# Cutting 1056 columns over three PSUM banks as 272 + 512 + 272 instead of three times 352

## The chip, the cores and the metric

The kernel runs on one core of a Trainium2 chip, in one launch. The metric is the device time of that launch in microseconds (us); lower is better. It was timed three times: 2106.73, 2107.96 and 2108.14 us, median 2107.96 us.

## The reference

One inference step of a small streaming encoder with two layers, for a prompt of 1024 frames and a sample of 32 frames that share the weights. In short:

```python
x = x + mixer(rmsnorm(x))     # layer 0: conv module and gated spatial mixing; layer 1: gated short convolution
x = x + (silu(conv3(g)) * up) @ w_down      # g, up = split(rmsnorm(x) @ w_up); every layer
y = rmsnorm(x)                              # at the end
```

Model width is 1024, the hidden width of the second line is 2816. All is in fp32. The convolution states and the normalised rows of the spatial mixer are outputs too.

## The kernel before, in words

Everything is held transposed: features on the 128 partitions, the 1024 + 32 = 1056 frames (`COLS`) as columns. `x` is eight tiles of 128 x 1056. A product in fp32 precision is made of three TensorE matmuls (`split_product`, lines 659 to 661): high part of the weights with the high part of the activations, high with low, low with high. Each matmul has its own weight load of 128 columns.

There are two kinds of matrix products.

- The *pairs* (functions `first_pair`, `pair`, `group`, `block_product`) work with half tiles of 528 columns, as two matmuls of 264 columns in two PSUM banks. The change doesn't touch them.
- The *tiles of three banks* work with all 1056 columns of one output tile, cut by `CUTS` into three pieces, one in each of three PSUM banks. There are two sets: set 0 is banks 0 to 2, set 1 is banks 3 to 5. For each of the input tiles k (8 in an input projection, `up_part`; 2 or 4 in an output projection, `down_tile`), PE goes through the pieces c = 0, 1, 2 and makes three matmuls for each. I call the three matmuls of one piece and one k a triple, and the nine of one k a k-step. An output tile with two k-steps is 18 matmuls.

Such tiles are 16 input tiles of the first mixer (8 k-steps each) and its 16 half output tiles (4 each), the outputs of the hidden layers (8 output tiles for each block of two k-steps), and the output of the second mixer. When a tile is done PE signals `tile_done`, an engine takes it out of PSUM and signals back, and PE goes on meanwhile with the tile in the other set. It comes back to a set only after a wait (`banks_free`, `down_banks_free`). The last output projection, at the end of the program, has cuts of its own (400, 400, 256) and isn't touched.

Three piles of columns of 352 end in different banks and are not adjacent, so a reader takes such a tile out in two instructions: one over the first two banks (704 columns, a strided view) and one over the third (352). On VectorE (DVE) that is `add_down` (lines 1761 and 1762, adds the tile to `x`), `times_r` (1730 and 1731) and a product of the spatial mixer (1927 and 1928); on ScalarE (ACT) the first tile (1363 and 1364) and four tiles `v` (1381 and 1383), which PE turns with nine transposes (745, 747) as soon as ACT has copied them.

The order on each engine is the order in which the code is written; there is no scheduler. Small results (sums of squares, spread statistics) are put into columns of a bank that the tile leaves free: with 352 columns these are columns 354 and up.

Of the kernel before, what the change touches and what calls it, by code (L numbers as in the profile page):

```python
# [29 lines left out]
ALU = mybir.AluOpType  # L30
ACT = mybir.ActivationFunctionType
# [4 lines left out]
DEC = 32  # L36
# [5 lines left out]
KD = D // P  # L42
SAMPLE = SEQ
COLS = SEQ + DEC
CUTS = (0, 352, 704, COLS)
CH = CUTS[1]
REST = COLS - CUTS[2]
GAP = 2
GAP_COLS = COLS + GAP
ROW_TILES = 9  # L50
# [8 lines left out]
AO_SAMPLE = SEQ + HA  # L59
# [68 lines left out]
ROW_REST = COLS - 8 * P  # L128
# [169 lines left out]
def build(nc, x_in, slabs, consts_in, mix_in, bs_in, lnv_in, y_out, a_state, c_state, f_state, v_out):  # L298
    with ExitStack() as ctx:
# [24 lines left out]
        r_rows, _ = place("r_rows", COLS)  # L324
# [42 lines left out]
        psum = ctx.enter_context(nc.psum_tensor("psum", [P, 8, 512], F32))  # L367
# [5 lines left out]
        x_t = x[:].rearrange("p (m n) -> p m n", m=KD)  # L373
# [11 lines left out]
        def chunk(c):  # L385
            return slice(CUTS[c], CUTS[c + 1])

# [8 lines left out]
        at = GW + GAP_COLS  # L396
# [26 lines left out]
        tmp = [work[:, i * COLS:(i + 1) * COLS] for i in range(2)]  # L423
# [8 lines left out]
        at = ROW_TILES * AW  # L432
# [52 lines left out]
        def two(ap):  # L485
            return ap.rearrange("p (c n) -> p c n", c=2)

        def neighbours(p, unit):
            at = UNITS[p].index(unit)
            return UNITS[p][at - 1], (UNITS[p] + [None])[at + 1]  # L490
# [15 lines left out]
        tile_evacuated = sem("tile_evacuated")  # L506
# [28 lines left out]
        v_evacuated = sem("v_evacuated")  # L535
# [120 lines left out]
        def _(pe):  # L656
# [7 lines left out]
                return slice(slab.start + i * P, slab.start + (i + 1) * P)  # L664

            def bank(pset, c):
                return psum[:, 3 * pset + c, 0:CUTS[c + 1] - CUTS[c]]

            def up_part(pset, slab, ks):
                last = None  # L670
# [30 lines left out]
            def rms_stats(out, tiles=range(ROW_TILES)):  # L701

                for t in tiles:
                    n = P if t < 8 else ROW_REST
                    last = nc.tensor.matmul(out[0:n, t:t + 1], sumsq[:, t * P:t * P + n], one[:],  # L705
                                            start=True, stop=True)
                if t == ROW_TILES - 1:
                    last.then_inc(stats_ready, 1)

            def rms_spread(p, rest):  # L710

                pe.wait_ge(r_col_ready, p + 1)
                for t in range(ROW_TILES):
                    n = P if t < 8 else ROW_REST
                    out = psum[:, 6 + t // 4, (t % 4) * P:(t % 4 + 1) * P] if t < 8 else rest
                    last = nc.tensor.transpose(out, r_col[0:n, t:t + 1].to_broadcast([n, P]), ident[0:n, 0:n])  # L716
                last.then_inc(r_spread, 1)

            def first_jobs():

                pe.wait_ge(first_half_ready, 1)
                for k in range(KD):
                    if k == 4:
                        slab_ready(0)
                    pe.wait_ge(xg_ready, k + 1)
                    last = up_part(0, plain_ring(0), [k])
                last.then_inc(tile_done, 1)
                pe.wait_ge(first_half_ready, 2)
                up_part(1, plain_ring(1), range(0, 4))
                slab_ready(1)  # L730
                up_part(1, plain_ring(1), range(4, 6))
                pe.wait_ge(tile_evacuated, evacuated(0))
                pe.wait_ge(squares_summed, DVE_SUMS)
                rms_stats(psum[:, 0, CH + 2:CH + 2 + ROW_TILES])
                up_part(1, plain_ring(1), range(6, KD)).then_inc(tile_done, 1)
                rms_spread(0, psum[:, 3, CH + 30:CH + 30 + ROW_REST])

            def turn_v(c):

# [44 lines left out]
            def spread_ln(n, col, job):  # L784


                b0 = 3 * ((job - 1) % 2)
                pe.wait_ge(tile_evacuated, evacuated(job - 1))
                if n == 0:
                    pe.wait_ge(neg_mean_ready, 2)  # L790
                    pe.wait_ge(row_stats, 2 * ROW_TILES)
                else:
                    pe.wait_ge(ln_copied, 1)
                for t in range(ROW_TILES):
                    k = P if t < 8 else DEC
                    out = psum[:, 6 + t // 4, (t % 4) * P:(t % 4 + 1) * P] if t < 8 else \
                        psum[:, b0, CH + 2:CH + 2 + DEC]
                    last = nc.tensor.transpose(out, col[0:k, t:t + 1].to_broadcast([k, P]), ident[0:k, 0:k])  # L798
                last.then_inc(ln_spread, 1)

# [467 lines left out]
        def _(act):  # L1268
# [82 lines left out]
            for m in range(KD):  # L1351
# [4 lines left out]
                if m >= KD - 2:  # L1356
# [3 lines left out]
            first_squares(*range(2, KD))  # L1360
            act.wait_ge(tile_done, 1)
            act.wait_ge(early_sum, 1)
            nc.scalar.activation(tmp[0][:, 0:CUTS[2]].rearrange("p (c n) -> p c n", c=2), psum[:, 0:2, 0:CH], ACT.Copy)
            nc.scalar.activation(tmp[0][:, chunk(2)], psum[:, 2, 0:REST], ACT.Copy).then_inc(tile_evacuated, 1)
            hi(2)
            act.wait_ge(r_spread, 1)
            nc.scalar.activation(r_rows[:, 0:1024], psum[:, 6:8, :].rearrange("p a b -> p (a b)"),
                                 ACT.Copy).then_inc(r_ready, 1)
            nc.scalar.activation(r_rows[:, 1024:COLS], psum[:, 3, CH + 30:CH + 30 + ROW_REST],
                                 ACT.Copy).then_inc(r_ready, 1)  # L1370

            def v_out_of_psum(c):

                job = JOB_V[c]
                act.wait_ge(tile_done, job + 1)
                if c == 0:
                    act.wait_ge(glu_written, 16)
                if c >= 2:
                    act.wait_ge(tile_done, JOB_VT[c - 2] + 1)
                b = 3 * (job % 2)  # L1380
                nc.scalar.activation(tmp[c % 2][:, 0:CUTS[2]].rearrange("p (c n) -> p c n", c=2),
                                     psum[:, b:b + 2, 0:CH], ACT.Copy)
                nc.scalar.activation(tmp[c % 2][:, chunk(2)], psum[:, b + 2, 0:REST],
                                     ACT.Copy).then_inc(v_evacuated, 1)

            def v_rows_out_of_psum(c):
                job = JOB_VT[c]
# [45 lines left out]
            def ln_out_of_psum(n, b0):  # L1433

                dst = tap_prod[n]
                act.wait_ge(ln_spread, n + 1)
                nc.scalar.activation(dst[:, 0:SEQ], psum[:, 6:8, :].rearrange("p a b -> p (a b)"), ACT.Copy)
                nc.scalar.activation(dst[:, AO_SAMPLE:AO_SAMPLE + DEC], psum[:, b0, CH + 2:CH + 2 + DEC],
                                     ACT.Copy).then_inc(ln_copied, 1)

            ln_out_of_psum(0, 0)
# [273 lines left out]

        @block.vector
        def _(dve):
            def wide_banks(pset):
                return psum[:, 3 * pset:3 * pset + 2, 0:CH]

            def rest_bank(pset, at=0, end=REST):
                return psum[:, 3 * pset + 2, at:end]

            def wide(ap):
                return ap[:, 0:CUTS[2]].rearrange("p (c n) -> p c n", c=2)

            def times_r(done, pset, out):

                dve.wait_ge(tile_done, done)
                dve.tensor_tensor(wide(out), wide_banks(pset), wide(r_rows), ALU.mult)  # L1730
                dve.tensor_tensor(out[:, chunk(2)], rest_bank(pset), r_rows[:, chunk(2)],
                                  ALU.mult).then_inc(tile_evacuated, 1)

            def late_squares(k, p, m, parts=square, cols=slice(0, COLS)):

# [18 lines left out]
            def add_down(done, before, pset, m, loaded=None):  # L1754

                if loaded is not None:
                    dve.wait_ge(x_loaded[m], loaded)
                dve.wait_ge(tile_done, done)

                dve.wait_ge(tile_evacuated, before)  # L1760
                dve.tensor_tensor(wide(x_t[:, m, :]), wide_banks(pset), wide(x_t[:, m, :]), ALU.add)  # L1761
                dve.tensor_tensor(x_t[:, m, chunk(2)], rest_bank(pset), x_t[:, m, chunk(2)],
                                  ALU.add).then_inc(tile_evacuated, 1)

            def ab_add(job, m):
                add_down(job + 1, evacuated(job - 1), job % 2, m, loaded=32)
# [4 lines left out]
            def mean_square(p, sums):  # L1771
                dve.wait_ge(stats_ready, p + 1)
                dve.tensor_scalar(mean_sq[:, 0:8], sums[:, 0:8], 1.0 / D, EPS, ALU.mult, ALU.add)
                dve.tensor_scalar(mean_sq[0:ROW_REST, 8:9], sums[0:ROW_REST, 8:9], 1.0 / D, EPS, ALU.mult,
                                  ALU.add).then_inc(mean_sq_ready, 1)
# [35 lines left out]
            for c in range(4):  # L1811
                dve.memset(a_in[c][:, 0:HA], 0.0).then_inc(glu_written, 1)
            dve.wait_ge(pad_cleared, 1)
            mean_square(0, psum[:, 0, CH + 2:CH + 2 + ROW_TILES])

            def ab_times_r(job, out):
                times_r(job + 1, job % 2, out)
# [104 lines left out]
            def gated_b(c):  # L1922

                job = JOB_S[c] + 1
                dve.wait_ge(tile_done, job + 1)
                dve.wait_ge(mix_times_r, c + 1)
                dve.tensor_tensor(wide(tmp[0]), wide_banks(job % 2), wide(tmp[1]), ALU.mult)
                dve.tensor_tensor(tmp[0][:, chunk(2)], rest_bank(job % 2), tmp[1][:, chunk(2)],
                                  ALU.mult).then_inc(tile_evacuated, 1)

            def b_low(c):
                dve.wait_ge(act_hi_ready, c + 1)
# [635 lines left out]
```

## Time and profile before

| what | value |
|---|---|
| median of three timed runs | 2107.96 us |
| profiled execution, span from first to last instruction | 2104.3 us |
| around the span (median less span) | 3.66 us |
| PE busy | 2088.9 us, 99% of the span |
| DVE busy | 1528.3 us, 73% |
| POOL busy | 960.8 us, 46% |
| ACT busy | 743.6 us, 35% |
| mean granted TensorE clock | 0.998 of full speed |

How to read it: busy time of PE counts an instruction as busy until its result has drained, so matmuls overlap in the record and a busy PE says only that there was always one under way. What a matmul costs in a stream is read from the distance of the starts, not from its duration.

### The profile page before, as it was taken

What the parts mean: (1) busy time and instruction counts of PE and PEld (TensorE: products, weight loads), DVE (VectorE), ACT (ScalarE), POOL (GpSimd) and SP (SyncE); (2) the same over time, 40 slices, a digit from 0 to 9 for tenths busy, and PEclk for the clock granted to TensorE, in tenths of its full rate; (3) what the DMA queues carried; (4) which work ended last, traced back from release to release, by engine and by line L of the source; (5) the groups of instructions that cost most, each with busy time, mean ns of one, the idle gap of its engine ahead of it and who ended that gap; (6) DMA issues with size and microseconds to landing.
All of it is one profiled execution on the core that took longest, in us unless ns stands there. A gap on an engine that the chain in (4) does not pass through costs nothing.

```text
span 2104.3 us, 36430 instructions
## 1 busy us (share of the span) xinstructions
PE 2088.9 (99%) x15402; PEld 2079.5 (99%) x15402; DVE 1528.3 (73%) x1863; ACT 743.6 (35%) x1143; POOL 960.8 (46%) x601
## 2 busy tenths in 40 slices
PE   9999999999999999999999999999999999999998
PEld 9999999999999999999999999999999999999997
DVE  6999679867666666666997677798666666766667
ACT  6564255332222232223633222453322233222234
POOL 4756435543434434434465344445344344444444
PEclk9999999999999999999999999999999999999999
DMA  4101311111111111111111111111111111011112
GB/s 166 51 31 42 125 61 41 61 43 40 61 41 61 53 49 41 52 51 51 51 41 61 41 61 41 51 51 52 47 43 51 51 61 51 31 61 41 61 43 83
DMA packets 34322, 115.38 MB, mean 55 GB/s; under 512 B 3888, under 2 KB 7472, under 8 KB 34160
## 3 DMA queue, kind: packets, MB, share of 16 engines
q1 hardware_dynamic: 34016, 112.52, 15.9%
q8 instruction: 122, 2.00, 0.4%
q10 hardware_dynamic: 144, 0.54, 0.1%
q14 instruction: 40, 0.33, 0.1%
HBM read 108.42 MB, written 4.62 MB: 54 GB/s over the span
## 4 chain that ended last, share of the span: by engine, by line
PE 98%; POOL 0%; ACT 0%; DMA 0%; DVE 0%; issue 0%; SPq 0%; POOLq 0%; DVEq 0%
PE psum L659 32%; PE psum L661 32%; PE psum L660 32%; PE psum L760 1%; DMA x<-x_t 0%; PE psum L705 0%; PE psum L780 0%; PE psum L716 0%; POOL x L1254 0%; SPq L590 0%; DVE work L1790 0%; POOL w_lo L1106 0%; PE psum L798 0%; ACT xs_hi L1298 0%; POOL w_lo L1211 0%
## 5 line engine op out<-in xcount | busy, mean ns | idle before, releaser
L659 PE MATMUL psum<-xs_hi,w_hi 128*128 128x264 f32 (+2 forms) x3784 | 1101.5, 291 | 2.8 <-DVE xs_lo L1750 0.6
L661 PE MATMUL psum<-xs_hi,w_lo 128*128 128x264 f32 (+2 forms) x3784 | 1100.1, 291 | 0.0
L660 PE MATMUL psum<-xs_lo,w_hi 128*128 128x264 f32 (+2 forms) x3784 | 1096.6, 290 | 0.0
L1106 POOL TENSOR_TENSOR w_lo<-raw,w_hi 128x512 fp32r<-128x512 f32 (+1 forms) x412 | 665.6, 1628 | 824.8 <-ACT w_hi L1293 740.0
L659 PEld LDWEIGHTS psum<-xs_hi,w_hi 128*128 128x128 f32 x3784 | 712.0, 188 | 5.4 <-issue 1.5
L661 PEld LDWEIGHTS psum<-xs_hi,w_lo 128*128 128x128 f32 x3784 | 711.4, 188 | 0.0
L660 PEld LDWEIGHTS psum<-xs_lo,w_hi 128*128 128x128 f32 x3784 | 711.4, 188 | 0.0
L659 PE MATMUL psum<-act_hi,w_hi 128*128 128x352 f32 x1200 | 388.5, 324 | 0.1
L661 PE MATMUL psum<-act_hi,w_lo 128*128 128x352 f32 x1200 | 388.2, 324 | 0.0
L660 PE MATMUL psum<-act_lo,w_hi 128*128 128x352 f32 x1200 | 385.5, 321 | 0.0
L1293 ACT ACTIVATE w_hi<-raw 128x512 fp32r<-128x512 f32 x383 | 234.0, 625 | 289.8 <-PE psum L661 269.0
L1761 DVE TENSOR_TENSOR x<-psum,x 128x704 f32<-128x704 f32 x200 | 177.9, 889 | 145.4 <-PE psum L661 143.2
L660 PEld LDWEIGHTS psum<-act_lo,w_hi 128*128 128x128 f32 x1200 | 227.4, 190 | 0.0
L659 PEld LDWEIGHTS psum<-act_hi,w_hi 128*128 128x128 f32 x1200 | 225.0, 188 | 1.1 <-issue 0.7
L661 PEld LDWEIGHTS psum<-act_hi,w_lo 128*128 128x128 f32 x1200 | 224.9, 187 | 0.0
L1790 DVE SCALAR_TENSOR_TENSOR work<-work,const 128x1058 f32<-128x1058 f32 x104 | 165.7, 1594 | 2.3
L1113 POOL TENSOR_TENSOR w_lo<-raw,w_hi 128x512 fp32r<-128x512 f32 x44 | 67.0, 1522 | 164.5 <-ACT w_hi L1280 164.5
L1556 ACT ACTIVATE work<-work 128x1024 f32<-128x1024 f32 x42 | 44.6, 1063 | 196.9 <-DVE work L1790 196.9
L1280 ACT ACTIVATE w_hi<-raw 128x1024 fp32r<-128x1024 f32 x52 | 55.1, 1059 | 160.5 <-PE psum L661 160.5
L1548 ACT ACTIVATE act_hi<-work 128x1056 fp32r<-128x1056 f32 x40 | 43.3, 1082 | 189.1 <-PE psum L661 189.1
L2280 DVE TENSOR_TENSOR work<-psum,work 128x528 f32<-128x528 f32 x53 | 37.4, 706 | 96.6 <-PE psum L661 96.6
L2285 DVE TENSOR_TENSOR work<-psum,work 128x528 f32<-128x528 f32 x53 | 37.5, 707 | 90.9 <-PE psum L661 90.7
(229 smaller groups left out, 1943.8 us busy)
## 6 DMA issues: line engine op xcount, KB each, us to landing
raw<-slabs SPq DMA_DIRECT2D x186, 512.0 KB, 3.2
x<-x_t SPq DMA_DIRECT2D x15, 528.0 KB, 6.5
y_t<-x SPq DMA_DIRECT2D x6, 400.0 KB, 3.0
raw<-slabs SPq DMA_DIRECT2D x4, 256.0 KB, 8.1
y_t<-x SPq DMA_DIRECT2D x1, 600.0 KB, 3.0
x<-x_t ACTq DMA_DIRECT2D x1, 528.0 KB, 4.9
x<-mix SPq DMA_DIRECT2D x1, 512.0 KB, 3.2
y_t<-x SPq DMA_DIRECT2D x1, 512.0 KB, 3.8
```

What stands on the lines that cost most here:

```text
L659: nc.tensor.matmul(out, w_hi[:, w], hi, start=start, stop=False, skip_group_check=reopen)
L660: nc.tensor.matmul(out, w_hi[:, w], lo, start=False, stop=False, skip_group_check=reopen)
L661: return nc.tensor.matmul(out, w_lo[:, w], hi, start=False, stop=stop, skip_group_check=reopen)
L1106: nc.gpsimd.tensor_tensor(w_lo[:, slab], src, w_hi[:, slab].bitcast(F32), ALU.subtract).then_inc(weights_ready, 1)
L1113: nc.gpsimd.tensor_tensor(w_lo[:, a], src[:, 0:ENTRY], w_hi[:, a].bitcast(F32), ALU.subtract)
L1280: nc.scalar.activation(w_hi[:, ring(p, unit, i)], raw_at(n), ACT.Copy).then_inc(weights_hi, 1)
L1293: nc.scalar.activation(w_hi[:, ring(p, unit, i)], entry(p, b, q, i), ACT.Copy).then_inc(weights_hi, 1)
L1548: nc.scalar.activation(ah[slot], prod[q], ACT.Copy).then_inc(act_hi_ready, 1)
L1556: nc.scalar.activation(f[:, 0:SEQ], conv_out[:, 0:SEQ], ACT.Silu)
L1761: dve.tensor_tensor(wide(x_t[:, m, :]), wide_banks(pset), wide(x_t[:, m, :]), ALU.add)
L1790: dve.scalar_tensor_tensor(out, conv_in[:, k:k + GAP_COLS], cst(w_name, w_at + k), out, ALU.mult, ALU.add).then_inc(conv_tap, 1)
L2285: dve.tensor_tensor(two(half(up, 0)), halves_of(Z_BANK), two(half(up, 0)), ALU.add).then_inc(tile_evacuated, 1)
```

## The change

`CUTS` becomes (0, 272, 784, 1056). The first piece goes to the last 272 columns of the first bank (it starts at column `EDGE` = 240), the second fills the middle bank, the third takes the first 272 columns of the third bank. The 1056 columns thus lie in one stretch across three banks, and each reader takes them with one instruction. The small results move to columns 0 and up of banks whose tile doesn't use them.

```diff
-CUTS = (0, 352, 704, COLS)
-CH = CUTS[1]
-REST = COLS - CUTS[2]
+CUTS = (0, 272, 784, COLS)
+EDGE = 512 - CUTS[1]
...
+        def tile_banks(pset):
+
+            three = psum[:, 3 * pset:3 * pset + 3, :].rearrange("p a b -> p (a b)")
+            return three[:, EDGE:EDGE + COLS]
...
             def bank(pset, c):
-                return psum[:, 3 * pset + c, 0:CUTS[c + 1] - CUTS[c]]
+                first = EDGE if c == 0 else 0
+                return psum[:, 3 * pset + c, first:first + CUTS[c + 1] - CUTS[c]]
...
-                rms_stats(psum[:, 0, CH + 2:CH + 2 + ROW_TILES])
+                rms_stats(psum[:, 0, 0:ROW_TILES])
                 up_part(1, plain_ring(1), range(6, KD)).then_inc(tile_done, 1)
-                rms_spread(0, psum[:, 3, CH + 30:CH + 30 + ROW_REST])
+                rms_spread(0, psum[:, 3, 0:ROW_REST])
...
-                nc.scalar.activation(tmp[c % 2][:, 0:CUTS[2]].rearrange("p (c n) -> p c n", c=2),
-                                     psum[:, b:b + 2, 0:CH], ACT.Copy)
-                nc.scalar.activation(tmp[c % 2][:, chunk(2)], psum[:, b + 2, 0:REST],
-                                     ACT.Copy).then_inc(v_evacuated, 1)
+                nc.scalar.activation(tmp[c % 2], tile_banks(job % 2), ACT.Copy).then_inc(v_evacuated, 1)
...
-                dve.tensor_tensor(wide(x_t[:, m, :]), wide_banks(pset), wide(x_t[:, m, :]), ALU.add)
-                dve.tensor_tensor(x_t[:, m, chunk(2)], rest_bank(pset), x_t[:, m, chunk(2)],
-                                  ALU.add).then_inc(tile_evacuated, 1)
+                dve.tensor_tensor(x_t[:, m, :], tile_banks(pset), x_t[:, m, :], ALU.add).then_inc(tile_evacuated, 1)
```

The other readers change in the same way. PE has the same number of matmuls in the same order with other widths. In an output projection with two k-steps PE's rows before are these (`act_hi` and `act_lo` are the halves of the activations, `w_hi` and `w_lo` those of the weights):

```order
L659 MATMUL psum<-act_hi,w_hi 128x352
L660 MATMUL psum<-act_lo,w_hi 128x352
L661 MATMUL psum<-act_hi,w_lo 128x352
L659 MATMUL psum<-act_hi,w_hi 128x352
L660 MATMUL psum<-act_lo,w_hi 128x352
L661 MATMUL psum<-act_hi,w_lo 128x352
L659 MATMUL psum<-act_hi,w_hi 128x352
L660 MATMUL psum<-act_lo,w_hi 128x352
L661 MATMUL psum<-act_hi,w_lo 128x352
```

At the same place after the change one k-step on PE reads:

```order
L663 MATMUL psum<-act_hi,w_hi 128x272
L664 MATMUL psum<-act_lo,w_hi 128x272
L665 MATMUL psum<-act_hi,w_lo 128x272
L663 MATMUL psum<-act_hi,w_hi 128x512
L664 MATMUL psum<-act_lo,w_hi 128x512
L665 MATMUL psum<-act_hi,w_lo 128x512
L663 MATMUL psum<-act_hi,w_hi 128x272
L664 MATMUL psum<-act_lo,w_hi 128x272
L665 MATMUL psum<-act_hi,w_lo 128x272
```

Three triples of 352 became one of 272, one of 512 and one of 272, and nothing else moved. On DVE, in the same output projection, before (`work` holds the convolution of the next block, `x` the sum that the tiles are added to):

```order
L1786 TENSOR_SCALAR work<-work,const 128x1058
L1761 TENSOR_TENSOR x<-psum,x 128x704
L1762 TENSOR_TENSOR x<-psum,x 128x352
L1790 SCALAR_TENSOR_TENSOR work<-work,const 128x1058
L1761 TENSOR_TENSOR x<-psum,x 128x704
L1762 TENSOR_TENSOR x<-psum,x 128x352
L1790 SCALAR_TENSOR_TENSOR work<-work,const 128x1058
```

And DVE there after the change:

```order
L1773 TENSOR_SCALAR work<-work,const 128x1058
L1750 TENSOR_TENSOR x<-psum,x 128x1056
L1777 SCALAR_TENSOR_TENSOR work<-work,const 128x1058
L1750 TENSOR_TENSOR x<-psum,x 128x1056
L1777 SCALAR_TENSOR_TENSOR work<-work,const 128x1058
```

Each pair of reads is one read; the work between them stands where it stood.

## Rows read from the trace of the kernel before

**Rows 1.** The page: busy time, share of the span and instructions of each engine.
```profile
PE 2088.9 (99%) x15402; PEld 2079.5 (99%) x15402; DVE 1528.3 (73%) x1863; ACT 743.6 (35%) x1143; POOL 960.8 (46%) x601
```

**Rows 2.** The page: the chain that ended last, by engine.
```profile
PE 98%; POOL 0%; ACT 0%; DMA 0%; DVE 0%; issue 0%; SPq 0%; POOLq 0%; DVEq 0%
```

**Rows 3.** Groups of PE by shape: count, busy us, mean ns of one, idle before.
```profile
L659 PE MATMUL psum<-act_hi,w_hi 128*128 128x352 f32 x1200 | 388.5, 324 | 0.1
...
L659 PE MATMUL psum<-xs_hi,w_hi 128*128 128x352 f32 x576 | 187.3, 325 | 2.8 <-DVE xs_lo L1750 0.6 <-DVE xs_lo L1794 0.6 <-POOL w_lo L1106 0.6
```

**Rows 4.** Timeline of PE, two stretches of 352: start us, duration us, instruction.
```profile
36.80 0.40 PE L659 MATMUL psum<-xs_hi,w_hi 128*128 128x352 f32 x1 [0.57 <-POOL w_lo L1106]
...
105.52 1.03 PE L745 MATMUL psum<-ident,work 128*128 128x128 f32 x8
...
261.39 0.43 PE L659 MATMUL psum<-xs_hi,w_hi 128*128 128x352 f32 x1
...
321.70 0.28 PE L659 MATMUL psum<-xs_hi,w_hi 128*128 128x264 f32 x1
```

**Rows 5.** Timeline of PE, an output projection and the pairs behind it.
```profile
538.07 0.32 PE L659 MATMUL psum<-act_hi,w_hi 128*128 128x352 f32 x1
...
561.27 0.28 PE L659 MATMUL psum<-xs_hi,w_hi 128*128 128x264 f32 x1
...
602.15 0.32 PE L659 MATMUL psum<-act_hi,w_hi 128*128 128x352 f32 x1
```

**Rows 6.** Timeline of PE, the last projection, whose pieces are 400 and 256 wide.
```profile
2067.18 0.34 PE L659 MATMUL psum<-xs_hi,w_hi 128*128 128x400 f32 x1
...
2079.18 0.34 PE L1048 MATMUL psum<-one,r_rows 128*100 128x1 f32 x3
...
2085.76 0.28 PE L659 MATMUL psum<-xs_hi,w_hi 128*128 128x256 f32 x1
...
2089.96 0.25 PE L1048 MATMUL psum<-one,r_rows 128*100 128x1 f32 x2
```

**Rows 7.** Groups of the weight loads: count, busy us, mean ns of one, idle before.
```profile
L660 PEld LDWEIGHTS psum<-act_lo,w_hi 128*128 128x128 f32 x1200 | 227.4, 190 | 0.0
```

**Rows 8.** Timeline of DVE beside the projection of rows 5.
```profile
541.17 0.89 DVE L1761 TENSOR_TENSOR x<-psum,x 128x704 f32<-128x704 f32 x1 [0.98 <-PE psum L661]
541.98 0.52 DVE L1762 TENSOR_TENSOR x<-psum,x 128x352 f32<-128x352 f32 x1
542.41 1.31 DVE L1790 SCALAR_TENSOR_TENSOR work<-work,const 128x1058 f32<-128x1058 f32 x1
544.07 0.89 DVE L1761 TENSOR_TENSOR x<-psum,x 128x704 f32<-128x704 f32 x1 [0.35 <-PE psum L661]
```

**Rows 9.** Groups of DVE that read PSUM, by shape.
```profile
L1761 DVE TENSOR_TENSOR x<-psum,x 128x704 f32<-128x704 f32 x200 | 177.9, 889 | 145.4 <-PE psum L661 143.2 <-issue 1.9
L1762 DVE TENSOR_TENSOR x<-psum,x 128x352 f32<-128x352 f32 x200 | 102.8, 514 | 0.0
```

**Rows 10.** Timeline of ACT at the first tile `v` but one.
```profile
105.72 0.76 ACT L1381 ACTIVATE work<-psum 128x704 f32<-128x704 f32 x1 [1.49 <-PE psum L661]
106.37 0.46 ACT L1383 ACTIVATE work<-psum 128x352 f32<-128x352 f32 x1
106.72 1.06 ACT L1274 ACTIVATE w_hi<-raw 128x1024 fp32r<-128x1024 f32 x1
107.66 1.03 ACT L1390 ACTIVATE x<-psum 128x1024 f32<-128x1024 f32 x1
```

**Rows 11.** Timeline of PE at the same place.
```profile
106.88 0.43 PE L659 MATMUL psum<-xs_hi,w_hi 128*128 128x352 f32 x1 [0.22 <-ACT work L1383]
```

**Rows 12.** Waits of PE: who, for whom, us in total, times, longest.
```profile
PE psum L814 <- POOL ident L1100: 1.7, 1, 1.7
PE psum L1060 <- POOL r_col L1245: 1.1, 1, 1.1
PE psum L1048 <- DVE r_rows L2420: 0.8, 1, 0.8
PE psum L659 <- DVE xs_lo L1750: 0.6, 1, 0.6
PE psum L659 <- DVE xs_lo L1794: 0.6, 1, 0.6
PE psum L659 <- POOL w_lo L1106: 0.6, 1, 0.6
PE psum L659 <- ACT work L1383: 0.4, 2, 0.2
PE psum L745 <- ACT work L1383: 0.3, 1, 0.3
```

More of the change, by code:

```diff
@@ L796, in spread_ln @@
                     out = psum[:, 6 + t // 4, (t % 4) * P:(t % 4 + 1) * P] if t < 8 else \
-                        psum[:, b0, CH + 2:CH + 2 + DEC]
+                        psum[:, b0, 0:DEC]
                     last = nc.tensor.transpose(out, col[0:k, t:t + 1].to_broadcast([k, P]), ident[0:k, 0:k])
@@ L1362, in _ @@
             act.wait_ge(early_sum, 1)
-            nc.scalar.activation(tmp[0][:, 0:CUTS[2]].rearrange("p (c n) -> p c n", c=2), psum[:, 0:2, 0:CH], ACT.Copy)
-            nc.scalar.activation(tmp[0][:, chunk(2)], psum[:, 2, 0:REST], ACT.Copy).then_inc(tile_evacuated, 1)
+            nc.scalar.activation(tmp[0], tile_banks(0), ACT.Copy).then_inc(tile_evacuated, 1)
             hi(2)
@@ L1368, in _ @@
                                  ACT.Copy).then_inc(r_ready, 1)
-            nc.scalar.activation(r_rows[:, 1024:COLS], psum[:, 3, CH + 30:CH + 30 + ROW_REST],
+            nc.scalar.activation(r_rows[:, 1024:COLS], psum[:, 3, 0:ROW_REST],
                                  ACT.Copy).then_inc(r_ready, 1)
@@ L1379, in v_out_of_psum @@
                     act.wait_ge(tile_done, JOB_VT[c - 2] + 1)
-                b = 3 * (job % 2)
-                nc.scalar.activation(tmp[c % 2][:, 0:CUTS[2]].rearrange("p (c n) -> p c n", c=2),
-                                     psum[:, b:b + 2, 0:CH], ACT.Copy)
-                nc.scalar.activation(tmp[c % 2][:, chunk(2)], psum[:, b + 2, 0:REST],
-                                     ACT.Copy).then_inc(v_evacuated, 1)
+                nc.scalar.activation(tmp[c % 2], tile_banks(job % 2), ACT.Copy).then_inc(v_evacuated, 1)
             def v_rows_out_of_psum(c):
@@ L1437, in ln_out_of_psum @@
                 nc.scalar.activation(dst[:, 0:SEQ], psum[:, 6:8, :].rearrange("p a b -> p (a b)"), ACT.Copy)
-                nc.scalar.activation(dst[:, AO_SAMPLE:AO_SAMPLE + DEC], psum[:, b0, CH + 2:CH + 2 + DEC],
+                nc.scalar.activation(dst[:, AO_SAMPLE:AO_SAMPLE + DEC], psum[:, b0, 0:DEC],
                                      ACT.Copy).then_inc(ln_copied, 1)
@@ L1717, in _ @@
         def _(dve):
[L1718 to L1725, printed above, removed]
             def times_r(done, pset, out):
                 dve.wait_ge(tile_done, done)
-                dve.tensor_tensor(wide(out), wide_banks(pset), wide(r_rows), ALU.mult)
-                dve.tensor_tensor(out[:, chunk(2)], rest_bank(pset), r_rows[:, chunk(2)],
-                                  ALU.mult).then_inc(tile_evacuated, 1)
+                dve.tensor_tensor(out, tile_banks(pset), r_rows[:], ALU.mult).then_inc(tile_evacuated, 1)
             def late_squares(k, p, m, parts=square, cols=slice(0, COLS)):
@@ L1813, in _ @@
             dve.wait_ge(pad_cleared, 1)
-            mean_square(0, psum[:, 0, CH + 2:CH + 2 + ROW_TILES])
+            mean_square(0, psum[:, 0, 0:ROW_TILES])
             def ab_times_r(job, out):
@@ L1926, in gated_b @@
                 dve.wait_ge(mix_times_r, c + 1)
-                dve.tensor_tensor(wide(tmp[0]), wide_banks(job % 2), wide(tmp[1]), ALU.mult)
-                dve.tensor_tensor(tmp[0][:, chunk(2)], rest_bank(job % 2), tmp[1][:, chunk(2)],
-                                  ALU.mult).then_inc(tile_evacuated, 1)
+                dve.tensor_tensor(tmp[0], tile_banks(job % 2), tmp[1], ALU.mult).then_inc(tile_evacuated, 1)
             def b_low(c):
```

## Prediction

> **What bounds the kernel now.** I read the page from the top. The busy line gives PE 2088.9 of 2104.3 us, with DVE at 73% and ACT at 35% [rows 1]; the chain that ended last lies 98% on PE and on no other engine for even one per cent [rows 2]. The waits of PE come next: all those listed add up to 6.1 us, half of them at the very start and end of the program, and the two that name a reader changed here (ACT's line 1383) are 0.4 and 0.3 us [rows 12]. So the time is the sum of PE's instructions. An edit that shortens a read on DVE or ACT can give back no more than the waits that such a read ends, while an edit that changes the cost of 5328 matmuls acts at once. The question is therefore what 272 and 512 columns cost on PE against 352.
>
> Durations don't answer it: a matmul of 352 columns is busy for 324 ns [rows 3], but in a stream starts lie much closer, since they overlap. I take distances of starts over long stretches without gaps, with the number of matmuls in them counted from the code.
> - 352 columns, output projection: from 538.07 to 561.27 us there are 8 tiles x 2 k-steps x 9 = 144 matmuls [rows 5]: 23.20 / 144 = 161.1 ns each.
> - 352 columns, input projection: from 36.80 to 105.52 us there are 6 tiles x 72 = 432 [rows 4]: 68.72 / 432 = 159.1 ns, a start after a wait included. The first mixer's output tiles, from 261.39 to 321.70 us with 10.5 tiles x 36 = 378 [rows 4], give 159.6 ns.
> - 264 columns: from 561.27 to 602.15 us there are two pairs of 7 x 24, so 336 [rows 5]: 40.88 / 336 = 121.7 ns.
> - 400 columns: from 2067.18 to 2079.18 us there are 11 tiles x 6 = 66 [rows 6]: 181.8 ns.
> - 256 columns: from 2085.76 to 2089.96 us there are 36 [rows 6]: 116.7 ns.
>
> Two things are to be seen. Cost goes almost in proportion to the columns: between 256 and 400 it is (181.8 - 116.7) / 144 = 0.452 ns a column, and the line through both has only 1 ns left at zero columns. And the same width has two levels, 159.1 and 161.1, in stretches that read other operands.
>
> **The change part by part.**
>
> *PE.* The number of matmuls and of weight loads stays. There are 1200 + 576 = 1776 of each of the three lines [rows 3], so 1776 triples of pieces (one of c = 0, one of c = 1, one of c = 2, per line and k-step). Each had 3 x 352 columns and now has 272 + 512 + 272, the same 1056. If cost is a straight line in columns, whatever its slope and its fixed part, the sum doesn't change. What can change it is a bend of that line between 400 and 512, which no row shows. So I bound it.
>   - Before: 3024 matmuls of the output projections with two k-steps (21 of them, 144 each) at 161.1 and the other 2304 at about 159.3, between 159.1 and 159.6, give 487.2 + 367.0 = 854.2 us, or 481.0 ns for three pieces.
>   - 272: 8 columns over 264 at 0.45 gives 125.3; 16 over 256 gives 123.9; middle 124.6.
>   - 512: on from 400 by 112 columns. The flattest slope that rows give is from 161.1 at 352 to 181.8 at 400, 0.431 a column: 230.1. The steepest is from 159.1 at 352, 0.473: 234.8. The slope from 256 to 400, over the longest base, gives 232.4; from 264, 0.442, gives 231.3. Middle 231.8.
>   - Three pieces after: 2 x 124.6 + 231.8 = 481.0 ns, against 481.0. From below 2 x 123.9 + 230.1 = 477.9, from above 2 x 125.3 + 234.8 = 485.4. Times 1776: 0 us, with ends at -5.5 and +7.8 us. I take the middle, because it goes by the longest base.
>
> Every nanosecond on a 512-column matmul is 1.8 us of the program; that is why the range can't be small.
>
> *DVE.* 211 reads (200 of `add_down`, 7 of `times_r`, 4 in the spatial mixer) lose one instruction each. A pair takes from 541.17 to 541.98 + 0.52 = 542.50 us, 1.33 us [rows 8]: the two overlap, so the sum of their durations, 1.40, overstates it. One read of 1056: from 889 at 704 and 514 at 352 [rows 9] the slope is 1.065 ns a column, so 889 + 375 = 1264 ns. That frees 0.07 us a read, about 14 us of DVE in all. It stands beside PE: DVE waited 143.2 us for PE just before these reads [rows 9], and a tile of 18 matmuls lasts 2.90 us, in which DVE has one read and about one other instruction of 1.31 us [rows 8]. The gain goes into that wait. If a read over bank borders were slower than the pair, the same slack of 0.35 to 0.98 us a tile [rows 8] covers it; the cost reaches PE only beyond that. Price: 0.
>
> *ACT.* Five tiles are read by ACT, and at three of the `v` tiles PE does wait for the end of the read [rows 11, 12]. The pair lasts from 105.72 to 106.83 us, 1.11 us; a read of 1024 columns takes 1.03 us [rows 10], so 1056 is about 1.06. PE gains 0.05 us four times, about 0.2 us. From above: all 0.7 us of waits on line 1383 go [rows 12]; from below 0 or a little less, if the copy is slower. I take 0.2, since the 1024-column row lies nearest.
>
> *Small results* go to other columns of banks under the same waits as before; the instructions are the same. Price: 0. No DMA and no queue changes.
>
> *Sum.* On the span: 0 - 0.2 us, 2104.1. The three timed runs lie 3.66 us above the profiled span at their median, 2107.96; with the same distance the forecast is **2107.7 us**.
>
> **The rivals.**
>
> *Faster: the dear level of 352 goes away.* Output projections with two k-steps run at 161.1 and input projections at 159.1 for the same shape [rows 4, 5], so 2 ns of each dear matmul are not columns but how its operands fall. Other start addresses (piece 1 starts 272 columns into a row, not 352) may end that. Price: 3024 x 2.0 ns = 6.0 us, time 2101.7. For it: there is a cheaper level, and the stretch at the dear one holds most of the matmuls. Against it: 264 columns, at 121.7, lie above the line of 256 and 400 too (120.3), so it is not special to 352, and cheap stretches may become dear in turn.
>
> *Slower: a matmul of a whole bank costs more than its columns.* The step from 264 to the cheap 352 is 0.425 ns a column, from there to 400 it is 0.473; if that bend goes on at 0.52, 512 costs 181.8 + 58.2 = 240.0, three pieces 2 x 125.1 + 240.0 = 490.2 (272 is 8 columns at 0.425 above 264), +9.2 ns, so +16.3 us: 2124. It decides from 512 at about 234.2 ns (481.0 + 2.4 - 2 x 124.6) on, where it passes what a measurement can tell. For it: the two steps. Against: by the dear 352 the steps are 0.448 and 0.431 and there is no bend. A milder form, the upper bound above, gives 2115.5.
>
> *Much faster: wide matmuls overlap.* If a matmul of a whole bank hid part of its stream behind its neighbours, 512 would start its successor earlier than 400 does now, at 181.8 ns or less; three pieces would be 431 and the time about 89 us less, 2019. Against: every row from 256 to 400 rises with the columns. The Trainium skill, "TensorE: Matmul & The Clock Gate", section "Back-to-back issue gap", has a rule of this kind: about 131 ns a matmul sustained at 512 columns, for streams of weight load and matmul. By it the sum would be some 180 us less. The trace of this kernel disagrees at 400 columns, which already take 181.8 ns.
>
> *The weight load becomes the bound of the narrow pieces.* A weight load is busy 190 ns [rows 7], longer than a 272-column matmul's share of 125. If it set the pace, 272 would cost 190 and three pieces 612: +232 us. Against: 256 and 264 columns, narrower still, run at 116.7 and 121.7 with the same loads [rows 5, 6].
>
> **How the numbers follow.** About 0.2% (4.2 us) is what a measurement of this kernel can tell from no change. Chances: the straight line, with what small shifts of level bring, 0.50, within 2103.7 to 2112.2; the dear level gone wholly or more, 0.28; a bend at 512 or cheap stretches turning dear, 0.20; wide overlap and the load bound 0.01 each. Faster is thus 0.29, same 0.50, slower 0.21. The forecast is the straight line's 2107.7. For 8 in 10 I go down to 2100 (the lower bound of PE, -5.5, and 2 us of level more) and up to 2115.5 (the upper bound, +7.8).
>
> **What would show it.** Starts of the matmuls in an output projection: 272 near 124.6 ns, 512 near 231.8, and 144 matmuls of a block again in 23.1 to 23.3 us. PE still 98% of the chain. DVE busy lower by the shorter sum of durations, 211 x 0.14 = 29 us, with its wait for PE longer by about 14 us. PE's wait on ACT's `v` read 0.1 to 0.2 us smaller. I am wrong if 512 is off the 230.1 to 234.8 band, or if PE waits at a tile's end where it didn't before.

## The result, and the profile after

The changed kernel takes 2111.26 us (median of 15 runs, 2110.52 to 2112.35) against 2106.87 us for the kernel before in the same rounds (15 runs, 2105.92 to 2109.42): ratio 1.0018, 95% interval [1.0011, 1.0025], so 4.4 us slower, more than noise. The forecast was 2107.7 us, no change; 2111.26 lies inside its range of 2100 to 2115.5 us. The profiled spans are 2104.3 and 2109.7 us, a difference of 5.4 us: the profiled execution before was a quick one, as 27 timed runs of that kernel span 2104.4 to 2107.0 us, median 2105.4.

The page after, busy line and chain by engine, against [rows 1, 2]:

```profile
PE 2094.5 (99%) x15402; PEld 2007.3 (95%) x15402; DVE 1522.3 (72%) x1652; ACT 742.5 (35%) x1138; POOL 960.1 (46%) x601
...
PE 94%; DVE 2%; POOL 1%; issue 1%; ACT 1%; DMA 0%; SPq 0%; POOLq 0%; ACTq 0%; DVEq 0%
```

PE is busy 5.6 us longer with as many instructions, and DVE and POOL have come into the chain. Busy time doesn't tell where the loss lies, since matmuls overlap in it; the distances of starts do. The stretches of [rows 4, 5] on PE's timeline after (start us, duration us, instruction):

```profile
37.00 0.36 PE L663 MATMUL psum<-xs_hi,w_hi 128*128 128x272 f32 x1 [0.54 <-POOL w_lo L1111]
...
106.84 0.27 PE L750 MATMUL psum<-ident,work 128*128 128x128 f32 x1
...
263.81 0.39 PE L663 MATMUL psum<-xs_hi,w_hi 128*128 128x272 f32 x1
...
325.17 0.36 PE L663 MATMUL psum<-xs_hi,w_hi 128*128 128x264 f32 x1 [0.39 <-POOL w_lo L1111]
...
541.43 0.29 PE L663 MATMUL psum<-act_hi,w_hi 128*128 128x272 f32 x1
...
564.66 0.29 PE L663 MATMUL psum<-xs_hi,w_hi 128*128 128x264 f32 x1
...
605.54 0.29 PE L663 MATMUL psum<-act_hi,w_hi 128*128 128x272 f32 x1
```

- Input projection, 432 matmuls: 106.84 - 37.00 = 69.84 us, before 68.72: 161.7 ns a matmul, before 159.1. It lost 1.1 us.
- From the first product of the input projection to the first of the mixer's output tiles: 263.81 - 37.00 = 226.81 us, before 224.59: 2.2 us lost, the 1.1 above among them.
- The mixer's output tiles, 378 matmuls: 325.17 - 263.81 = 61.36 us, before 60.31: 1.05 us lost, half of it a new wait at the end of the row 325.17.
- Output projection with two k-steps, 144 matmuls: 23.23 us, before 23.20. The pairs behind it: 40.88 us, as before. Times 21 projections this is only 0.6 us.

So this part of the loss isn't where most of the matmuls are (the 21 projections) but where the 352-column matmuls had been cheap. The second part stands in the waits of PE after, against [rows 12]:

```profile
PE psum L663 <- POOL w_lo L1111: 2.3, 4, 0.7
PE psum L819 <- POOL ident L1105: 1.7, 1, 1.7
...
PE psum L663 <- ACT work L1384: 0.3, 2, 0.2
PE psum L750 <- ACT work L1384: 0.3, 1, 0.3
```

PE waited once for POOL's `w_lo` before (0.6 us, at the start); now four times. The three new ones all stand ahead of a *first pair*, at 325, 1039 and 1384 us; counted from one start to the next, where the row's idle time leaves out 0.16 us, they delay PE by 0.55, 0.84 and 0.86 us. Together: 2.2 + 0.5 + 0.6 + 0.55 + 0.84 + 0.86 = 5.6 us, and 0.2 before 37.00 us, against 5.4 in the spans. The 0.4 us between them stands behind the first pairs: each of the three waits costs another 0.07 us at the next matmul, and the transposes of `r_col` behind each of the three pairs (line 716, now 721) win back 0.23, 0.19 and 0.20 us. At the first, PE started them 0.34 us after the last matmul before (344.06 and 344.40 us), and 0.12 us after it now (347.60 and 347.72).

### The profile page after: what moved, and what is told of

Read it like the earlier page. It is cut to its first block, busy times and chain, and to the rows that moved or that the text cites. A ratio compares the mean times of both kernels' runs of the same rounds, so it can differ in the third digit from the quotient of the medians.

```text
span 2109.7 us, 36214 instructions
## 1 busy us (share of the span) xinstructions
PE 2094.5 (99%) x15402; PEld 2007.3 (95%) x15402; DVE 1522.3 (72%) x1652; ACT 742.5 (35%) x1138; POOL 960.1 (46%) x601
## 4 chain that ended last, share of the span: by engine, by line
PE 94%; DVE 2%; POOL 1%; issue 1%; ACT 1%; DMA 0%; SPq 0%; POOLq 0%; ACTq 0%; DVEq 0%
PE psum L663 31%; PE psum L665 31%; PE psum L664 31%; POOL w_lo L1111 1%; PE psum L765 1%; DVE xs_lo L2030 1%; DVE xs_lo L1781 1%; DMA x<-x_t 0%; DVE x L1750 0%; DVE work L2068 0%; PE psum L710 0%; PE psum L785 0%; DVE work L2070 0%; POOL x L1259 0%; ACT work L1477 0%
## 5 line engine op out<-in xcount | busy, mean ns | idle before, releaser
L665 PE MATMUL psum<-act_hi,w_lo 128*128 128x272 f32 (+1 forms) x1200 | 388.6, 324 | 0.0
L663 PE MATMUL psum<-act_hi,w_hi 128*128 128x272 f32 (+1 forms) x1200 | 388.1, 323 | 0.0
L664 PE MATMUL psum<-act_lo,w_hi 128*128 128x272 f32 (+1 forms) x1200 | 387.9, 323 | 0.0
L1750 DVE TENSOR_TENSOR x<-psum,x 128x1056 f32<-128x1056 f32 x200 | 251.2, 1256 | 154.6 <-PE psum L665 152.5
```

Of the source, the lines that this page charges most:

```text
L663: nc.tensor.matmul(out, w_hi[:, w], hi, start=start, stop=False, skip_group_check=reopen)
L664: nc.tensor.matmul(out, w_hi[:, w], lo, start=False, stop=False, skip_group_check=reopen)
L665: return nc.tensor.matmul(out, w_lo[:, w], hi, start=False, stop=stop, skip_group_check=reopen)
L1750: dve.tensor_tensor(x_t[:, m, :], tile_banks(pset), x_t[:, m, :], ALU.add).then_inc(tile_evacuated, 1)
```

## The experiments

The questions: (1) is it the widths on PE or the single read? (2) what sets the cost of a matmul of the same width? For (2) there were three theories: A1, the start addresses of the pieces; A2, that a piece fills a bank; A3, the moment at which a stream of matmuls is entered. I give the cost of a k-step (all its matmuls over the 1056 columns, nine of them with three pieces) as a mean of distances of starts, and leave out the first k-step behind a wait; 161.1 ns in the prediction is 1450 ns a k-step.

### One read alone, cuts of 352

All readers take the three banks as one 3-D view; `CUTS` stay.

```diff
+        def tile_banks(pset):
+            return psum[:, 3 * pset:3 * pset + 3, 0:CH]
...
-                dve.tensor_tensor(wide(x_t[:, m, :]), wide_banks(pset), wide(x_t[:, m, :]), ALU.add)
-                dve.tensor_tensor(x_t[:, m, chunk(2)], rest_bank(pset), x_t[:, m, chunk(2)],
+                dve.tensor_tensor(three(x_t[:, m, :]), tile_banks(pset), three(x_t[:, m, :]),
...
```

> The cuts of before (three times 352), but each tile is read by one instruction over three banks (a view of 3 x 352). Theory A (the widths on PE cost the 4 us, the single read costs nothing): within 0.1% of the kernel before, 2106 to 2108 us, input projections again at about 159.1 ns a matmul, output projections with two k-steps at 161.1. Rival B (the single read moves DVE and ACT so that PE waits later): about 4 us slower than before, as the changed kernel is, with input projections at 159.1 ns but more waiting of PE.

Measured: 2108.61 us against 2107.45, ratio 1.0006 [0.9998, 1.0015]. The k-steps are those of before, but for one input projection of two tiles (1450 ns for 1440) and the first few k-steps of the mixer's output tiles. PE's waits for `w_lo` in its trace:

```profile
PE psum L665 <- POOL w_lo L1112: 2.9, 4, 0.8
```

The three new waits come with the single read alone. Their price is 2.1 us of span (2106.4 against 2104.3) and 1.2 us of the time, whose interval just takes in no change.

### New cuts alone, two reads

`CUTS` as in the change, but each tile is read in 784 and 272 columns.

```diff
-                dve.tensor_tensor(x_t[:, m, :], tile_banks(pset), x_t[:, m, :], ALU.add).then_inc(tile_evacuated, 1)
+                dve.tensor_tensor(x_t[:, m, 0:CUTS[2]], tile_banks(pset)[:, 0:CUTS[2]], x_t[:, m, 0:CUTS[2]], ALU.add)
+                dve.tensor_tensor(x_t[:, m, chunk(2)], tile_banks(pset)[:, chunk(2)], x_t[:, m, chunk(2)],
...
```

> The cuts 272, 512, 272 with two reads for each tile (784 and 272 columns), so only PE differs from before. Theory A: the whole loss is there, 2110 to 2112 us, k-steps of 1449 and 1457 ns in turn in the input projections. Rival B: no loss, 2106 to 2108 us.

Measured: 2111.12 us, ratio 1.0016 [1.0008, 1.0025]. The widths alone bring most of the loss. The k-steps are 1449 and 1457 ns in turn in the input projections and in the 21 output projections; in the mixer's output tiles they are 1429 to 1455, mean 1445, where the kernel before has 1434. All this is as in the changed kernel. PE's wait for `w_lo` is that of the start alone:

```profile
PE psum L663 <- POOL w_lo L1111: 0.5, 1, 0.5
```

### Other cuts: 256, 512, 288

```diff
-CUTS = (0, 352, 704, COLS)
+CUTS = (0, 256, 768, COLS)
```

The rest as in the change, one read.

> Cuts 256, 512, 288, still one stretch and one read; the pieces start at bytes 0, 1024 and 3072 of a row, multiples of 256, where 272, 512, 272 start at 1088 and 3136, odd multiples of 64. Theory A1 (the start of the stream decides the level): back at 1428 to 1434 ns a k-step in the input projections, as before, or lower, and 2104 to 2108 us. Rival A2 (a matmul that fills a bank costs more whatever its start): k-steps stay at about 1453 ns and the time at 2110 to 2112 us.

Measured: 2107.44 us, ratio 0.9999 [0.9990, 1.0008]. One of the 21 output projections, from its first product to the pair behind it:

```profile
539.66 0.28 PE L663 MATMUL psum<-act_hi,w_hi 128*128 128x256 f32 x1
...
562.71 0.28 PE L663 MATMUL psum<-xs_hi,w_hi 128*128 128x264 f32 x1
```

That is 23.05 us, or 1440 ns a k-step, 10 below before, so a middle piece of a whole bank is not dear in itself. The same cuts take 1440 ns in some input projections and 1457 in others, and 1447 in the mixer's output tiles. Of the single read's waits two are there (0.6 us each, at 1036 and 1381 us). What the output projections gain, 21 x 0.15 = 3.2 us, the other stretches and these waits take.

### Streams of eleven cut lists in one program

The kernel before, with streams of 16 k-steps of each cut list added ahead of an input projection and ahead of an output projection, into free banks; the list of 352 stands first and last.

```diff
+                for cuts in PROBE:
+                    for k in ks:
+                        for c in range(len(cuts) - 1):
+                            split_product(psum[:, bank0 + c % 3, 0:cuts[c + 1] - cuts[c]], tile_at(slab, at(k)), ...
```

> The kernel before, with streams of extra matmuls ahead of the third input projection (16 k-steps of nine for each of twelve lists of cuts, operands of that projection) and ahead of one output projection (16 k-steps each, operands of that one); their results are overwritten. It costs about 2 x 12 x 16 x 1.44 = 550 us, so its time says nothing; the mean k-step of each list is read. Theory A1 (start address): lists whose pieces all start at multiples of 128 bytes (352 three times; 256, 512, 288; 288, 512, 256; 320, 416, 320; 320, 512, 224; 384, 384, 288) at 1430 ns in the first place, lists with a piece at an odd multiple of 64 bytes (272, 512, 272; 336, 384, 336; 272, 272, 512; 512, 272, 272) at 1450 or more. Rival A2 (a full bank): all lists with 512 at 1450, all without at 1430. Rival A3 (a level that a stretch falls into by chance): no order by either.

Three rows of PE give the first list and the second at the second place, two more the last list (the row behind each list is the next list's first):

```profile
816.69 0.32 PE L659 MATMUL psum<-act_hi,w_hi 128*128 128x352 f32 x1
...
839.89 0.28 PE L659 MATMUL psum<-act_hi,w_hi 128*128 128x272 f32 x1
...
863.13 0.28 PE L659 MATMUL psum<-act_hi,w_hi 128*128 128x256 f32 x1
...
1071.98 0.32 PE L659 MATMUL psum<-act_hi,w_hi 128*128 128x352 f32 x1
...
1095.02 0.32 PE L659 MATMUL psum<-act_hi,w_hi 128*128 128x352 f32 x1
```

The same list of 352, with the same operands and banks, takes 23.20 us the first time (1450 a k-step) and 23.04 the last (1440); at the first place, ahead of the input projection, it is at 1440 both times. At the second place 272, 512, 272 takes 23.24. By finer starts: 272/512/272 1453; 256/512/288 1457; 288/512/256 1450; 336/384/336 1443; 320/416/320 1447; 320/512/224 1463; 512/272/272 1443; 272/272/512 1443; 384/384/288 1453; four times 264 1450; each of these is alike at both places. A1 falls: the lists with a start at an odd multiple of 64 bytes, which it put at 1450 or more, lie between 1443 and 1453, those without, which it put at 1430, between 1440 and 1463. A2 falls: lists with a whole bank lie between 1443 and 1463, those without between 1440 and 1453; only a small price of a whole bank stays possible, as no list with one has been seen below 1440. What speaks for A3 is the 352 that depends on what ran ahead. Each other list had the same list ahead of it at both places, so these figures don't rank the lists: 256/512/288, 1457 here, takes 1440 in the experiment above.

### Two reads only for the tile ahead of each first pair

The first experiment, with the old pair of reads for tile 6 where a first pair follows.

```diff
-                add_down(job + 1, evacuated(job - 1), job % 2, m, loaded=32)
+                add_down(job + 1, evacuated(job - 1), job % 2, m, loaded=32, parts=2 if m == 6 else 1)
```

> Three times 352 with one read a tile as in the run e1, except the seventh tile (m = 6) ahead of each first pair, three reads in all, which are two instructions again. Theory C (the single read of that tile ends 70 ns sooner, so DVE's next instruction starts 20 ns ahead of POOL's second half of w_lo in place of 20 ns behind it, POOL takes 2.4 us for 1.3, and PE waits 0.8 to 1.0 us for the weights, three times): POOL's second half is back at about 1.3 us, the three waits are gone, and the time is 2 to 2.7 us under that of e1, at or just under the kernel before, 2106 to 2107.5 us. Rival: the waits come from the single reads in general; they stay, 2108.6 us.

Measured: 2106.79 us, ratio 0.9997 [0.9988, 1.0006]; the three waits are gone. The mechanism stands in the rows of DVE and POOL ahead of the second of the three first pairs; the other two show the same order. The changed kernel, DVE and then POOL:

```profile
1034.91 1.25 DVE L1750 TENSOR_TENSOR x<-psum,x 128x1056 f32<-128x1056 f32 x1
1036.08 1.30 DVE L2030 SCALAR_TENSOR_TENSOR xs_lo<-x,const,xs_hi 128x1056 fp32r<-128x1056 f32 x1
1037.31 2.34 DVE L2057 TENSOR_TENSOR r_rows<-r_rows,work 128x1056 f32<-128x1056 f32 x1
...
1036.10 2.42 POOL L1111 TENSOR_TENSOR w_lo<-raw,w_hi 128x512 fp32r<-128x512 f32 x1
...
1038.78 0.36 PE L663 MATMUL psum<-xs_hi,w_hi 128*128 128x264 f32 x1 [0.68 <-POOL w_lo L1111]
```

The kernel before, at the same place:

```profile
1031.38 0.88 DVE L1761 TENSOR_TENSOR x<-psum,x 128x704 f32<-128x704 f32 x1
1032.18 0.51 DVE L1762 TENSOR_TENSOR x<-psum,x 128x352 f32<-128x352 f32 x1
1032.61 2.38 DVE L2045 SCALAR_TENSOR_TENSOR xs_lo<-x,const,xs_hi 128x1056 fp32r<-128x1056 f32 x1
...
1032.59 1.28 POOL L1106 TENSOR_TENSOR w_lo<-raw,w_hi 128x512 fp32r<-128x512 f32 x1
```

The first experiment, where POOL's two halves of `w_lo` are one row:

```profile
1031.21 4.36 POOL L1112 TENSOR_TENSOR w_lo<-raw,w_hi 128x512 fp32r<-128x512 f32 x2 [2.70 <-ACT w_hi L1299]
```

And this one, where both halves take 1.1 us less and DVE pays instead:

```profile
1033.48 2.36 DVE L2047 SCALAR_TENSOR_TENSOR xs_lo<-x,const,xs_hi 128x1056 fp32r<-128x1056 f32 x1
...
1031.51 3.22 POOL L1112 TENSOR_TENSOR w_lo<-raw,w_hi 128x512 fp32r<-128x512 f32 x2 [2.71 <-ACT w_hi L1299]
```

Before, POOL starts 20 ns ahead of DVE: it takes 1.28 us and DVE 2.38. After, DVE is through with the read 0.06 us sooner (1036.08 - 1034.91 = 1.17 us from its start to the next instruction, before 1032.61 - 1031.38 = 1.23) and starts 20 ns ahead of POOL: it takes 1.30 us and POOL 2.42. Whoever starts second takes about 1.1 us longer. The first pair needs both `xs_lo` and `w_lo`, but `w_lo` sooner. The Trainium skill, "SBUF — State Buffer", section "Who interferes with whom", says that a DVE instruction with two inputs in SBUF contends with a GpSimd instruction that reads SBUF, and that the order of issue decides who is blocked. These rows agree, at a difference of 20 ns.

The trace of this experiment has a second result. In the input projection of [rows 4] PE's instructions are those of before, yet the 432 matmuls take longer:

```profile
37.72 0.43 PE L665 MATMUL psum<-xs_hi,w_hi 128*128 128x352 f32 x1
...
106.94 0.27 PE L751 MATMUL psum<-ident,work 128*128 128x128 f32 x1
```

69.22 us against 68.72 [rows 4]: 1440 ns a k-step for 1430. Before, PE had waited 0.57 us ahead of the first of them; here it came to it without that wait. This too speaks for A3.

### Entries: 21 projections, each entered by other work

In the kernel before, each output projection gets small PE work ahead of it, into a bank that its first product overwrites: nothing, transposes, or matmuls of 1 to 512 columns.

```diff
+                    if m == 0:
+                        pe.wait_ge(act_ready, ACT0[p] + 2 * b + 1)
+                        enter(slab)
```

> The kernel before with another small piece of PE work ahead of each of the 21 output projections with two k-steps, overwritten at once: nothing; one or two transposes of 32 x 32; one of 128; one column; one product of 64, 128, 192, 256, 288, 320, 352, 384, 400, 416, 448, 480 or 512 columns; two of 512; three of 400; three of 272. The 144 matmuls behind have the same shapes and addresses as before. Theory A3 (the level of a stream of 352 is fixed by the moment at which it is entered): the k-steps behind fall on several levels, about 1430, 1440 or 1450 ns, by what was put in. Rival A1 (start addresses and operands fix it): 1450 ns behind every one.

From the second tile's first product to the end of the projection there are 14 k-steps; three of the 21 (no entry, a transpose of 128 columns, a matmul of 128 columns):

```profile
413.06 0.32 PE L659 MATMUL psum<-act_hi,w_hi 128*128 128x352 f32 x1
433.36 0.28 PE L659 MATMUL psum<-xs_hi,w_hi 128*128 128x264 f32 x1
...
605.75 0.32 PE L659 MATMUL psum<-act_hi,w_hi 128*128 128x352 f32 x1
625.77 0.28 PE L659 MATMUL psum<-xs_hi,w_hi 128*128 128x264 f32 x1
...
797.87 0.32 PE L659 MATMUL psum<-act_hi,w_hi 128*128 128x352 f32 x1
818.03 0.28 PE L659 MATMUL psum<-xs_hi,w_hi 128*128 128x264 f32 x1
```

20.30, 20.02 and 20.16 us: 1450, 1430 and 1440 ns a k-step. All 21 fall on these three levels and hold them to the end of the projection. 1430: one transpose of 32 or 128, 64, 192, 288, 384, 480 columns, 3 x 272. 1440: 128, 256, 320, 352, 2 x 512. 1450: nothing, two transposes, one column, 400, 416, 448, 512, 3 x 400. The matmuls of the projection have the same shapes and addresses each time. Every entry stands at another projection here; that it is the entry and not the place which counts, the kernel before and the next but one show, where the same 21 projections run all at 1450 and, behind one kind of entry, all at 1430. With that A3 is shown. What the entry does inside PE no row shows.

### The same entries in the changed kernel

The same edit, on the changed kernel.

> The changed kernel (272, 512, 272, one read) with the 21 entries of the run p2. Theory A4 (these widths have no cheaper level, whatever the entry): 1449 and 1457 ns a k-step behind all of them. Rival (the level is as open as with 352, and the changed kernel merely falls on a dear one each time): k-steps of about 1430 or 1440 ns behind some of them, and the same cuts could be as fast as before with another entry.

Behind every one of the 21 entries the k-steps are 1449 and 1457, mean 1453. Two of them, no entry and a transpose of 128:

```profile
416.46 0.29 PE L663 MATMUL psum<-act_hi,w_hi 128*128 128x272 f32 x1
436.81 0.29 PE L663 MATMUL psum<-xs_hi,w_hi 128*128 128x264 f32 x1
...
609.61 0.29 PE L663 MATMUL psum<-act_hi,w_hi 128*128 128x272 f32 x1
629.96 0.29 PE L663 MATMUL psum<-xs_hi,w_hi 128*128 128x264 f32 x1
```

20.35 us both times. Behind all these entries the new cuts have one level, 3 ns above the dearest of 352. That is the first cause: the 21 projections had stood on 1450 and lose little; the input projections that had stood on 1430 lose 23 ns in each k-step, and the mixer's output tiles 11 (1434 to 1445).

### A faster kernel: one matmul of 192 columns ahead of each projection

```diff
+            def enter(slab):
...
+                nc.tensor.matmul(psum[:, 0, 0:192], w_hi[:, tile_at(slab, 0)], ah[0][:, 0:192], start=True, stop=True)
```

On the kernel before; the product is overwritten.

> The kernel before with one added matmul of 192 columns ahead of each of the 21 output projections with two k-steps (its result is overwritten by the first product). In the run p2 this entry put the stream on 1428 and 1432 ns a k-step, and the block was over 0.209 us sooner in spite of the added work. Theory A3: 21 x 0.209 = 4.4 us faster, 2102.5 to 2103.5 us, ratio 0.998. Rival (another wait takes what PE gains, since the pairs behind start earlier): no change, 2107 us.

Measured: 2104.11 us against 2107.57, ratio 0.9983 [0.9974, 0.9992]. All 21 run at 1430.

```profile
539.22 0.25 PE L991 MATMUL psum<-act_hi,w_hi 128*128 128x192 f32 x1
539.30 0.35 PE L659 MATMUL psum<-act_hi,w_hi 128*128 128x352 f32 x1
562.21 0.28 PE L659 MATMUL psum<-xs_hi,w_hi 128*128 128x264 f32 x1
```

22.91 us for the 144 matmuls against 23.20 [rows 5]; of the 0.29 us gained the entry takes 0.08 back.

### The same without added columns: one matmul split in two

In each projection one or two matmuls of the second k-step are split, 21 ways in the first of these two kernels, 112 + 240 in all 21 in the second.

```diff
+                    parts = ((0, w), (w, CH)) if j < n else ((0, CH),)
+                    for at, end in parts:
+                        nc.tensor.matmul(psum[:, 3 * pset + c, at:end], wt[:, tile_at(slab, i)], ...
```

> The kernel before with no added columns: in the second k-step of each of the 21 output projections the first one or two matmuls are divided in two (16, 32, 64, 80, 96, 112, 128, 144, 160 or 176 columns and the rest; in the last projection 192). Theory A3: a shift of the stream by the cost of the added short matmul, some 20 to 60 ns, puts some of them on 1430 ns and others on 1440 or 1450; the best ones end the projection up to 0.25 us sooner than 23.2 us. Rival: only a gap at the entry changes the level, all stay at 1450 ns.

One matmul split at 64, 112, 128 or 192: 1430; at 80: 1440; at 16, 32, 96, 144, 160 or 176: 1450. Two split at 16, 32, 64, 96, 128 or 176: 1430; at 112, 144 or 160: 1440; at 80: 1450. Again three levels; the whole of a projection is shortest with one split at 112, 128 or 192: 23.09 us from the start of the last matmul ahead of it to its end, 23.33 without.

> The kernel before, where in the second k-step of each of the 21 output projections the first matmul of 352 columns is divided into 112 and 240; no column is added. In the run p3 this one ended the projection after 23.091 us, against 23.327 without it. Theory A3: 21 x 0.236 = 5.0 us faster on PE; the run v0 gave 3.5 of 4.4 us, so 2102.5 to 2104 us. Rival (what other engines wait for eats the gain beyond v0's): 2104 us or more, as v0.

Measured: 2102.88 us against 2107.31, ratio 0.9979 [0.9970, 0.9988], the fastest kernel of the study. Its projection at [rows 5]:

```profile
538.99 0.32 PE L659 MATMUL psum<-act_hi,w_hi 128*128 128x352 f32 x1
...
561.95 0.28 PE L659 MATMUL psum<-xs_hi,w_hi 128*128 128x264 f32 x1
```

22.96 us with the split against 23.20; times 21 that is 5.0 us, of which the time shows 4.4.

## Why the prediction was wrong

**The step that failed** is that of PE: "If cost is a straight line in columns, whatever its slope and its fixed part, the sum doesn't change." The cost of a matmul isn't a function of its columns alone. 352 has three levels, 1430, 1440 and 1450 ns for nine, set by how the stream was entered; 272/512/272 had one in every projection, 1453. A k-step after, by the first row of each of its pieces and of the next k-step:

```profile
544.31 0.29 PE L663 MATMUL psum<-act_hi,w_hi 128*128 128x272 f32 x1
...
544.70 0.40 PE L663 MATMUL psum<-act_hi,w_hi 128*128 128x512 f32 x1
...
545.39 0.28 PE L663 MATMUL psum<-act_hi,w_hi 128*128 128x272 f32 x1
...
545.76 0.29 PE L663 MATMUL psum<-act_hi,w_hi 128*128 128x272 f32 x1
```

Over the 14 k-steps of this projection behind its first tile a matmul of 512 columns takes 232.6 ns, inside the band of 230.1 to 234.8, and one of 272 takes 127.0 as the first piece and 124.9 as the third. Their mean, 125.9, lies above the bounds 123.9 to 125.3. So the term "Three pieces after", put at 481.0 ns, measured 484.4 (1453.3 / 3) in the projections, inside 477.9 to 485.4, and most of the 3.4 ns is the two pieces of 272. (The middle of the 512 term, 231.8, isn't the value over the longest base either, as the prediction says: that was 232.4.) The prediction saw two levels in its own rows, 159.1 and 161.1, laid them to the operands and put them into an average; it did not ask at which of them the new cuts would stand, for the cheap stretches as well as the dear ones.

**The step on DVE** failed in one place: "The gain goes into that wait." It does so beside the output projections. Ahead of the three first pairs DVE doesn't wait for PE: there the time saved moves its next instruction past POOL's, and PE waits. The prediction's test, "or if PE waits at a tile's end where it didn't before", catches this. In numbers, the reads after, against [rows 9]:

```profile
L1750 DVE TENSOR_TENSOR x<-psum,x 128x1056 f32<-128x1056 f32 x200 | 251.2, 1256 | 154.6 <-PE psum L665 152.5 <-issue 2.0
```

One read takes 1256 ns (1264 expected); the sum of durations falls from 177.9 + 102.8 = 280.7 to 251.2 us (29 expected), the page's DVE busy time by only 6.0 us. It counts the overlap of a pair once, which leaves some 13 us of these reads (264.1 us for the pairs), and other instructions took longer, `r_rows<-r_rows,work` 6.6 us in all. The wait for PE grows by 9.3 us (14 expected).

**ACT**: the size is too small to be told in the time. The waits of PE on the copy went from 0.4 + 0.3 to 0.3 + 0.3 us, about the 0.2 expected. **Small results**: no new wait; price 0 held.

**The rivals.** The bend at 512 (2124 us) didn't come: 512 measured 232.6, below the 234.2 from which it decides, and 256/512/288 is as fast as before. Wide overlap and the load bound didn't come. The faster rival was right that the dear level isn't columns and wrong that other start addresses end it; the two fast kernels show that it can be had, 3.5 and 4.4 us of the 6.0 priced, on the old cuts. What came is the clause at its end, "cheap stretches may become dear in turn".

What stays open: why 352 has three levels, 256/512/288 at least two and 272/512/272 one behind all entries tried, and why an entry picks a level. The runs show only that it isn't the start address, the bank or the width alone. Each kernel's levels are read from one execution; whether another execution of it stands on others no trace shows.

## What to carry to other kernels

Where the same matmul shape shows two costs in two stretches, measure which the new shape will take in each stretch before averaging them: the cheap one is what an edit can lose. In a PE-bound kernel with long streams it is worth trying one small or split matmul at the entry of each. A read made 0.06 us shorter can cost 0.8 us where two engines start within tens of nanoseconds of each other; look for such pairs ahead of the instructions that PE waits for.

## What the runs showed of the hardware

- In the input and output projections a stream of matmuls of 352 columns keeps one of three paces, 1430, 1440 or 1450 ns for nine, through 16 k-steps and more (48 in one input projection, at 1430 in one run and at 1440 in another), and one matmul of 64 or 192 columns ahead of it, or one split, changes it. The granted clock was 0.998 of full speed in both kernels.
- Of a DVE instruction with two inputs in SBUF and a POOL instruction with two, started 20 ns apart, the first took 1.3 us and the second 2.4, whichever it was.
- The page's busy time of the weight loads fell from 2079.5 to 2007.3 us with as many loads. The time rose by 4.4 us all the same.
